# A routed expert layer: the looped pair of passes as the last round, its result kept on chip and spread to the tokens by a weighted one-hot product

**Trace summary.** The page is one execution under the profiler, slowest core; times in us unless marked ns, Lnnn a source line. Parts: engine busy times, 40 slices in busy tenths (PEclk is TensorE's granted clock), DMA queues, the critical chain, the costliest instruction groups (busy, mean ns, idle before and its releaser), DMA issues.

```text
span 1268.8 us, 14371 instructions
## 1 busy us (share of the span) xinstructions
PE 1169.7 (92%) x4993; PEld 614.1 (48%) x4993; DVE 721.2 (57%) x1551; ACT 384.4 (30%) x838; POOL 238.1 (19%) x316
## 2 busy tenths in 40 slices
PE   6999899999899998999768999999999989899963
PEld 3566564444565445433234556556666434643321
DVE  0599875424632896521148883568886778651115
ACT  1433543334000104111153543434655210511111
POOL 5533310000100100104027010022324110000501
PEclk9999899999999999999889999999999989999997
DMA  9775203383963772999686332244445698199974
GB/s 381 268 235 196 83 19 131 118 269 117 404 237 99 277 293 94 385 420 423 281 315 229 103 100 83 95 142 132 143 145 179 200 400 349 66 410 425 424 283 149
DMA packets 76615, 288.70 MB, mean 228 GB/s; under 512 B 7662, under 2 KB 19150, under 8 KB 62590
## 3 DMA queue, kind: packets, MB, share of 16 engines
q1 hardware_dynamic: 42128, 185.35, 38.3%
q0 software_dynamic: 16992, 64.77, 13.9%
q10 hardware_dynamic: 17424, 37.67, 8.4%
HBM read 259.33 MB, written 28.43 MB: 227 GB/s over the span
## 4 chain that ended last, share of the span: by engine, by line
PE 54%; DVE 19%; DMA 11%; issue 10%; ACT 5%; SPq 1%; POOL 0%; ACTq 0%; POOLq 0%; DVEq 0%
PE bank L640 12%; PE bank L829 6%; PE bank L660 6%; DVE arena L2102 6%; DMA ring<-in_moe_gu 5%; PE bank L1058 4%; DVE arena L2127 4%; PE bank L1239 3%; PE bank L849 3%; DVE arena L2696 2%; PE bank L1094 2%; DMA arena<-in_ada_wT 2%; PE bank L933 2%; PE bank L984 1%; PE bank L1026 1%
## 5 line engine op out<-in xcount | busy, mean ns | idle before, releaser
L640 PE MATMUL bank<-hT,ring 128*128 128x384 f32 x896 | 301.4, 496 | 12.0 <-ACT arena L1692 5.4
L640 PEld LDWEIGHTS bank<-hT,ring 128*128 128x128 f32 x896 | 171.9, 194 | 133.1 <-issue 14.4
L660 PE MATMUL bank<-ring,arena 128*128 128x512 f32 (+1 forms) x512 | 173.9, 606 | 1.0 <-DVE arena L2291 1.0
L2102 DVE SCALAR_TENSOR_TENSOR arena<-arena 128x1024 f32<-128x1024 f32 x106 | 142.7, 1346 | 20.4 <-DMA arena<-in_ada_wT 12.9
L2127 DVE SCALAR_TENSOR_TENSOR arena<-arena,par 128x388 f32<-128x388 f32 x160 | 108.3, 680 | 53.3 <-ACT arena L1692 48.3
L660 PEld LDWEIGHTS bank<-ring,arena 128*128 128x128 f32 (+1 forms) x512 | 72.2, 194 | 92.9 <-issue 88.3
L829 PE MATMUL bank<-arena,hT 128*64 128x512 f32 (+2 forms) x384 | 101.2, 605 | 0.9 <-issue 0.9
L1239 PE MATMUL bank<-hT,ring 128*128 128x384 f32 x256 | 96.9, 504 | 0.8 <-ACT arena L1692 0.8
L1492 POOL DMA_DIRECT2D arena<-in_ada_wT x74 | 39.6, 538 | 230.5 <-DVE arena L2102 223.2
L1619 POOL TENSOR_TENSOR arena<-arena 128x192 f32<-128x192 f32 x64 | 42.7, 697 | 209.0 <-PE bank L1272 154.1
L2768 DVE TENSOR_TENSOR arena<-arena 128x1024 f32<-128x1024 f32 x32 | 42.1, 1317 | 35.3 <-ACT arena L1992 35.3
(11 more groups left out here) (426 smaller groups left out, 1632.7 us busy)
## 6 DMA issues: line engine op xcount, KB each, us to landing
arena<-in_moe_gu SPq DMA_DIRECT2D x50, 1024.0 KB, 17.7
arena<-in_ada_wT POOLq DMA_DIRECT2D x74, 512.0 KB, 7.1
arena<-in_moe_dn SPq DMA_DIRECT2D x28, 1024.0 KB, 16.4
ring<-in_b_w_in SPq DMA_DIRECT2D x40, 512.0 KB, 3.5
ring<-in_a_w_in SPq DMA_DIRECT2D x32, 512.0 KB, 7.4
ring<-in_moe_gu SPq DMA_DIRECT2D x14, 1024.0 KB, 18.4
arena<-acs_rows ACTq DMA_DIRECT2D x32, 384.0 KB, 3.5
yg<-arena ACTq DMA_DIRECT2D x18, 512.0 KB, 8.0
```

What stands on the lines that cost most here:

```text
L640: last = mm(keys[j][1][:, 0:T], w[:, k, P * j:P * j + P], hT[:, 4 * half + k, :], start=half == 0 and k == 0, stop=half == 1 and k == 3, s ...
L660: last = mm(keys[t][1][p:p + tokens.shape[1], :], tokens, w[:, j, :], start=k == 0, stop=k == KE - 1, skip_group_check=True)
L2102: ins = ve.scalar_tensor_tensor(out=products, in0=column_slot(i), scalar=1.0, in1=rows[:, v, :], op0=ALU.mult, op1=ALU.mult, accum_out=mod ...
```

**Old kernel.**

| what | value |
|---|---|
| time, median of 3 runs | 1267.18 us (1265.31 to 1270.03) |
| the profiled execution: its own time, its span | 1271.69 us, 1268.8 us |
| PE busy, share of the span | 1169.7 us, 92% |
| DVE busy, share | 721.2 us, 57% |
| chain that ended last, by engine | PE 54%, DVE 19%, DMA 11%, issue 10%, ACT 5% |
| looped down product (L911), first layer / second layer, start | 628.68 / 1225.23 us |
| second layer: slot list (L2562) to the first pass's product (L2519), on the chain of waits | 1117.88 to 1120.69 us |

**Reference program.**

```python
def _hier_moe(h, w_rg, b_rg, w_re, b_re, w_gate, w_up, w_down):
    glog = (h @ w_rg + b_rg).astype(jnp.float32)
    gp, gi = lax.top_k(jax.nn.softmax(glog, axis=-1), 1)
    oh_g = jax.nn.one_hot(gi[..., 0], MOE_GROUPS, dtype=jnp.float32)
...
    ev, ei = lax.top_k(elog_sel, TOP_K_E)
    ew = jax.nn.softmax(ev, axis=-1) * gp
...
    a = jax.nn.silu(jnp.einsum('bld,gedf->blgef', h, w_gate)) * jnp.einsum('bld,gedf->blgef', h, w_up)
    return jnp.einsum('blgef,gefd->bld', a * combine[..., None], w_down)

# reference(), end of a layer
        fp = _hier_moe(xp * (1.0 + mp[4]) + mp[3], *wm)
        xp = _layer_norm(ALPHA * xp + mp[5] * fp, ln_w[i, 1], ln_b[i, 1])
```

**Change tried.** The rounds are put in another order: overflow first, the pair of the last two places in the last round. The last round's result is not stored; each round opens with the store of the result of the round before (the first one stores what is in the tile). Tokens whose slot lies in the last round get a zero weight in `w_diag` and gather row 0; their share comes from a 128x128 matrix per token tile (`m_w`, turned to `m_wT`) that holds a token's weight at its place in the round, times the result on chip (`m_o`), added into the same banks. The gathered rows, the gate rows and the new matrices lie in spent weight slots. The steps that plan the rounds, the weights' diagonals and the gate rows (`gate_rows`, `diagonals`, `rows_kept`) run between the static passes.

```diff
@@ layout @@
-        m_y = region(2 * NT * D, 0)[0].rearrange("p (i t c) -> p i t c", i=2, t=NT)
+        spent_at = lambda m: mring_at + (m % MRING + 3) % 12 * MSLAB
+        m_y = region(2 * NT * D, spent_at(34))[0].rearrange("p (i t c) -> p i t c", i=2, t=NT)
+        late_rows = v3(region(2 * D, spent_at(33))[0], 2)
+        m_w = v3(region(NT * P, spent_at(32))[0], NT)
+        m_wT = v3(region(NT * P)[0], NT)
...
@@ -922,17 +946,23 @@
                         pe.wait_ge(*occupant[b])
                         occupant[b] = None
 
-                ring_banks[0], next_bank[0] = 5, 0
-                gate_rows(2 * l + 1)
+                ring_banks[0], next_bank[0] = 8, 0
+                pe.wait_ge(read("gr"), gr_no(2 * l + 1, 1) + 2)
+                keys = {}
                 for t in range(NT):
-                    pe.wait_ge(sem("weighted"), l + 1)
+                    for half in (0, 1):
+                        keys[t, half] = claim(pe, "mix")
+                        mm(keys[t, half][1][:, :], m_wT[:, t, :], m_o[:, 0, 512 * half:512 * half + 512], start=True, stop=False)
+                for t in range(NT):
+                    pe.wait_ge(sem("weighted"), 2 * l + 1)
                     pe.wait_ge(*rows_landed(l, t))
                     for half in (0, 1):
-                        key, ps = claim(pe, "mix")
+                        key, ps = keys[t, half]
                         for i in (0, 1):
                             last = mm(ps[:, :], w_diag[:, t, i, :], m_y[:, i, t, 512 * half:512 * half + 512],
-                                      start=i == 0, stop=i == 1)
+                                      start=False, stop=i == 1)
                         finish(last, key)
+                ring_banks[0], next_bank[0] = 5, 0
 
             pe.wait_ge(sem("consts"), 1)
...
@@ -677,10 +687,10 @@
                         part(1, kp, t)
                         at(2, 4 * t + kp - 4)
 
-            def gate_rows(n):
-                for k in range(4):
+            def gate_rows(n, parts=range(4)):
+                for k in parts:
                     pe.wait_ge(sem("diag_ready"), 4 * n + k + 1)
-                    key, ps = claim(pe, "gr", bank=(5, 7)[k % 2] if n == 2 else 6 + k % 2)
+                    key, ps = claim(pe, "gr", bank=None if n % 2 else (5, 7)[k % 2] if n == 2 else 6 + k % 2)
                     finish(mm(ps[:, :], ones[:, :], g_diag[:, k % 2, :], start=True, stop=True), key)
 
...
@@ -806,6 +816,13 @@
                     p = UNITS[q][i][0]
                     return last_use(q, p) and all(p != later for later, _, _ in UNITS[q][i + 1:])
 
+                def turn_weights():
+                    pe.wait_ge(sem("weighted"), 2 * l + 2)
+                    key, ps = claim(pe, "gr")
+                    for t in range(NT):
+                        last = nc.tensor.transpose(ps[:, P * t:P * t + P], m_w[:, t, :], ident[:, :])
+                    finish(last, key)
+
                 def turn_tokens(q):
                     n = 16 * (NPAIR // 2 * l + q // 2 + q % 2)
                     pe.wait_ge(sem(f"xc_in{q % 2}"), n if q % 2 else n + columns_in(l, 3))
...
@@ -862,7 +881,11 @@
                     turn_tokens(q + 1)
                     down(q - 1)
                     turn_acts(q)
-                    if q == 2:
+                    if q == 6:
+                        gate_rows(2 * l + 1, (0, 1))
+                    if q == 7:
+                        turn_weights()
+                    if q == 3:
                         pe.wait_ge(sem("sel_ready"), (3 * NT + 1) * (l + 1))
                         key, ps = claim(pe, "tok2", freed_at=(sem("tok_ready"), 3 * l + 3))
                         for i in range(MAXOQ):
@@ -871,6 +894,7 @@
                                           start=i + t == 0, stop=t == NT - 1, skip_group_check=True)
                         finish(last, key)
                 down(NPAIR - 1)
+                gate_rows(2 * l + 1, (2, 3))
                 g, x0, x1, a, d0, d1 = loop_banks[l] = [(next_bank[0] + i) % 8 for i in range(6)]
                 pe.wait_ge(read("txA"), TURNED * (l + 1))
                 pe.wait_ge(read("txB"), TURNED * (l + 1))
...
@@ -1548,7 +1578,7 @@
                 pool.wait_ge(filled, group["xn", 12 * l + 5][1])
                 pl.iota(slot_no[:, :], pattern=[[1, MAXOQ * P]], base=1, channel_multiplier=0,
                         allow_small_or_imprecise_dtypes=True)
-                pl.iota(chunk_no[:, :], pattern=[[1, MAXO]], base=0, channel_multiplier=0,
+                pl.iota(chunk_no[:, :], pattern=[[1, MAXO + 2]], base=0, channel_multiplier=0,
                         allow_small_or_imprecise_dtypes=True)
                 pl.iota(m_e64[:, :], pattern=[[CAP, 16]], base=0, channel_multiplier=0,
                         allow_small_or_imprecise_dtypes=True)
@@ -1573,6 +1603,7 @@
                 rounds = pool.value_load(plan[0:1, ROUNDS:ROUNDS + 1], min_val=1, max_val=MAXOQ)
                 at = NPAIR + MAXOQ
                 with pool.Fori(0, rounds) as p:
+                    pool.wait_ge(sem("over_pe" + L), p * 4 + 2)
                     pl.tensor_copy(tok_at[:, at:at + 1], tok_at[:, bass.ds(p + NPAIR + 1, 1)]).then_inc(sem("o_at" + L), 1)
                     pool.wait_ge(sem("o_at" + L), p + 1)
                     pl.tensor_tensor(out=m_seen, in0=ident[:, 0:1], in1=ident[:, 0:1], op=ALU.add)
@@ -1580,7 +1611,6 @@
                         out=m_xc[:, 0, :], out_offset=None, in_=htok[:, :],
                         in_offset=bass.IndirectOffsetOnAxis(tok_at[:, at:at + 1], 0),
                     ).then_inc(sem("ox_in" + L), 16)
-                    pool.wait_ge(sem("over_pe" + L), p * 4 + 2)
                 pool.wait_ge(sem("slots_ready"), l + 1)
                 pool.wait_ge(sem("x_new"), 6 * l + NT)
                 pool.wait_ge(sem("o_out" + L), rounds * 16 + 16)
@@ -1593,7 +1623,8 @@
                             out=m_y[:, i, t, :], out_offset=None, in_=yg[:, :],
                             in_offset=bass.IndirectOffsetOnAxis(slots[:, NT * i + t:NT * i + t + 1], 0),
                         ).then_inc(sem(f"pool_in{t}"), 16)
-
+                pool.wait_ge(sem("held_used" + L), rounds * OVER + OVER)
+                pl.tensor_tensor(out=m_spent, in0=ident[:, 0:1], in1=ident[:, 0:1], op=ALU.add)
 
             pool.wait_ge(filled, group["scan_done", 0])
             for s in range(CST):
...
@@ -1793,10 +1824,10 @@
                 ps = await_bank(act, "in", KE + c)
                 ac(a_sz[:, c, :], ps[:, 0:T], ACT.Silu).then_inc(read("in"), 1)
 
-            def rows_kept(n):
-                for k in range(4):
-                    ps = await_bank(act, "gr", 4 * n + k)
-                    ac(g_rows[:, k // 2, 512 * (k % 2):512 * (k % 2) + 512], ps[:, :], ACT.Copy).then_inc(read("gr"), 1)
+            def rows_kept(n, parts=range(4)):
+                for k in parts:
+                    ps = await_bank(act, "gr", gr_no(n, k))
+                    ac(gate_row(n)[:, k // 2, 512 * (k % 2):512 * (k % 2) + 512], ps[:, :], ACT.Copy).then_inc(read("gr"), 1)
 
             def deviation(n, t):
                 act.wait_ge(sem("var_ready"), NT * n + t + 1)
@@ -1861,7 +1892,13 @@
                     tokens(q + 1)
                     result(q - 1)
                     acts(q)
+                    if q == 6:
+                        rows_kept(2 * l + 1, (0, 1))
+                    if q == 7:
+                        ps = await_bank(act, "gr", gr_no(2 * l + 1, 1) + 1)
+                        ac(m_wT.rearrange("p t c -> p (t c)"), ps[:, 0:T], ACT.Copy).then_inc(read("gr"), 1)
                 result(NPAIR - 1)
+                rows_kept(2 * l + 1, (2, 3))
 
                 act.wait_ge(sem("planned"), 2 * l + 2)
                 rounds = act.value_load(plan[0:1, ROUNDS:ROUNDS + 1], min_val=1, max_val=MAXOQ)
@@ -1869,19 +1906,19 @@
                 ac(m_mark, ident[:, 0:1], ACT.Copy).then_inc(sem("o_out" + L), 16)
                 g, x0, _, a, d0, _ = loop_banks[l]
                 with act.Fori(0, rounds) as p:
+                    act.dma_start(yg[bass.ds(p * P + NEXP * CAP, P), :], m_o[:, 0, :]).then_inc(sem("o_out" + L), 16)
                     act.wait_ge(sem("held_used" + L), p * OVER + (OVER + 4))
                     ac(m_sg[:, 0, :], banks[g][:, 0:FF], ACT.Silu).then_inc(sem("over_act" + L), 1)
-                    act.wait_ge(sem("over_pe" + L), p * 4 + 1)
+                    act.wait_ge(sem("over_pe" + L), p * 4 + 3)
                     ac(m_hg[:, 0, 0:512], banks[x0][:, :], ACT.Copy).then_inc(sem("over_act" + L), 1)
-                    act.wait_ge(sem("over_pe" + L), p * 4 + 3)
+                    act.wait_ge(sem("over_pe" + L), p * 4 + 5)
                     ac(m_aT, banks[a][:, 0:FF], ACT.Copy).then_inc(sem("over_act" + L), 1)
-                    act.wait_ge(sem("over_pe" + L), p * 4 + 4)
+                    act.wait_ge(sem("over_pe" + L), p * 4 + 6)
```

(127 more changed lines are left out.)

**Effect.** Change in run time: -1.5%.

| | before | after |
|---|---|---|
| time, median of 4 runs | 1268.29 us (1265.31 to 1270.03) | 1249.47 us (1247.44 to 1252.76) |
| span of the profiled execution | 1268.8 us | 1246.1 us |

The ratio is 0.9848, 95% interval 0.9828 to 0.9868: 18.8 us faster by the medians. The two profiled executions differ by 22.7 us, more than the medians: the one of after is the second fastest of its four runs, and the one of before, at 1271.69 us, was slower than all four of its runs.

A forecast was written before the change was run, and what follows sets the result against it. The looped passes were taken to wait for weights at 410 to 425 GB/s, with the gain behind the loop, in store, gather and landing. 9 + 5.7 - 1 + 0.5, about 14 us, gave 1253 us, range 1244 to 1260.

The forecast's parts named there:

- moving planning and gate rows: Between the expert passes: planning steps leaving (2.8 us) and gate rows moving in (3.86 us) mostly cancel, worth 0 to 1 us a layer.
- The products of the second layer start 7.5 us sooner, and run 1.5 us faster: Second layer's end: weighting starts near 1235.8 instead of 1243.29 and its row records lose the idle before them, 9 us in all.
- The one-hot products: New on the path behind the looped copy: six products, 12 records, about 5.5 us, scaled from the gate rows' 3.86 us for 8.
- The 24 records on the gathered rows: Second layer's weighting: 12.54 us after an idle PE should become 10.5 to 11.5 us without the idle.
- The first layer gains 5.7 us: First layer's end: products near 639.2 against 643.69, and 11.96 us become about 10.8, together 5.7 us.
- The opening store costs 0.5 us a layer: Start of each round: the store shares the DMA with the last weights, costing about 0.5 us a layer.
- The sum: Whole kernel: 9 + 5.7 - 1 + 0.5, about 14 us gained.

**Why the prediction was right, and what its sum left out.**

The main cause of the measured outcome is the round trip that left the path at the end of both expert stages. Before, the last round's 128 rows were stored, gathered and landed before TensorE could weight anything: 13.54 us from the end of the copy to the first product in the second layer. With the last round alone put back to store and gather, and all the moved work kept, the kernel took 1265.4 us (ratio to before 0.9983) and TensorE again stood idle for 16.16 us; with the result on chip it took 1249.5 us. About 16 of the 19 us are this part, with what follows from it in the next stage.

Point by point:

- **TensorE's work before the looped weights land is not the limit, so moving planning and gate rows was to be worth 0 to 1 us a layer.** Right in size: the moved work alone measured 2 us, not clear of none. TensorE's waits in front of the looped gate and up products (4.0 us before in the first layer, 3.3 in the second) fell to none and 1.2 us, with the 3.9 us of the gate rows' products now standing there. For the planning steps the reason, read from the two traces alone, was another one. They left the chain of waits, 2.8 us long, but the second pass of the second layer started only 0.3 us sooner against the routing steps ahead of it (L2472, L2508: 12.71 and 12.44 us), that of the first layer not at all. The first pass's gate and up products and the transposes behind them had run beside the planning and ended just as late. A row on the chain of waits is worth only its lead over the next chain.
- **The products of the second layer start 7.5 us sooner, and run 1.5 us faster: 9 us.** From the end of the looped copy to the first of these products 13.54 us became 6.07, and the products took 10.46 us instead of 12.54: 9.5 us. The one-hot products were put at 5.5 us and took 5.39. The 24 records on the gathered rows were put at 10.5 to 11.5 us; before, their first 4.2 us behind the idle time had a granted clock of 0.52, after, all of them had 1.00, with no idle before them: the gathered rows were there in time.
- **The first layer gains 5.7 us.** Counted as the sum counts it, from the end of the looped copy to the end of the weighting products, 22.5 us became 16.4: 6.0 us, and 6.1 against a second trace of before. The traces of before and after differ by 7.9 us at that point since 1.9 us came ahead of the copy, where this trace of before had the second half of its looped gate and up products at a granted clock of 0.51 (6.52 us for 16 records). The second trace had them at 1.00 (3.65 us) and ended its weighting products at 653.34; against that the whole gain up to there is 5.6 us.
- **The opening store costs 0.5 us a layer.** The looped down products did wait 1.78 and 1.27 us more, and with the store left out those waits were gone, but the times (1246.8 and 1249.5 us) have overlapping intervals, and with the gate rows put back behind the loop the kernel has the store and did not wait there. This term stays unsettled, between nothing and some 2.7 us in all.
- **Left out of the sum: what hangs on the landing of the gathered rows behind the stage.** The sum was 14 us and the measurement 18.8. The two traces have 5.4 us of gain between the two expert stages, which the sum put at nothing without saying so. About 1.5 us is the load of the norm rows, which waits for the gathered rows: it left 9.4 us sooner, GpSimd's norm work overlapped less of VectorE's column sums, and those run in 1.22 us instead of 3.25 when it is done. Another 2.8 us lie at the second mixer's closing projection with the gate rows in front of it (62.0 us became 59.3). In all three traces of kernels that gather the last round's rows it ran its first 20 records at a mean granted clock of 0.69 to 0.71 (7.7 to 7.9 us), behind a wait of 3.4 to 4.0 us; in all three of kernels with the on-chip result the clock was 1.00 (5.61 us), behind 2.9 to 3.1 us. Why the wait was shorter was not traced, and neither were the last 1.2 us, which lie inside the mixer.

Work that filled the old wait had to move with it: with the gate rows alone put back behind the loop the kernel took 1256.5 us, 7.0 us more, close to twice the 3.87 us of their four products.

**What to carry to other kernels.**

When the last piece of work goes out to memory only to come back, keep that piece on chip and let the round trip serve the earlier pieces, whose wait is hidden by it; price the gain as the idle time in front of the consumer less the new products. Whatever used the old wait as free time becomes a cost the moment the wait goes, so move it to a place where another wait covers it. Ask also what is released by the transfer that now lands earlier: loads and side work of the next stage shift with it, and may collide with less or with more.

**What the runs showed of the hardware.**

- VectorE's scalar_tensor_tensor on 128x1024 with both inputs in SBUF took 1.22 us alone and 3.25 us while GpSimd ran tensor_tensor on 128x1024; GpSimd's took 2.35 us at its shortest and 3.21 to 3.33 us beside it. The Trainium skill, SBUF — State Buffer, section "Who interferes with whom", says that a VectorE instruction with two SBUF inputs contends with a GpSimd instruction that reads SBUF. The traces agree.
- Distances of the same work move by 1 to 2 us between two traces of one kernel: in the kernel before, the first layer's looped gate and up weights let TensorE go on 96.6 us after the second pass's start in one trace and 98.2 us after it in the other. The landing itself hardly moved (620.28 and 620.71); the second pass started 1.2 us apart, because the first pass's 32 records ran at a granted clock of 0.81 in one trace (8.78 us) and of 1.00 in the other (7.09 us). Waits of that size at one place, in one trace, should not be read as an effect.
- In the first layer of the kernel before, the second half of the looped gate and up products had a granted clock of 0.51 in one trace (16 records in 6.52 us, the 1.2 GHz level) and of 1.00 in the other (3.65 us), with no edit between them. TensorE had been idle for 4.03 us in front of them in the first trace, and for 1.33 us in the second, where the first half, behind 2.89 us of idle, had 0.71.
